# Delta stage of a hybrid decoder kernel: the next head's K slab made inside a head, the recurrence cut into pieces, small diagonal blocks inverted by substitution

## The diff under test

Heads no longer stand alone. The K slab of head h+1 is multiplied, convolved, normalised and scaled inside head h, so that a head begins with p1 and goes on with its Q slab. K of head 0 is made ahead of the loop.

The recurrence becomes a generator, `scan_steps`, of 19 pieces: u of a chunk, then s and o of it, and at the end the sample states. `woven` cuts a dense group after 9 and 18 of its 24 matmuls and puts a piece behind each part.

The 2 x 2 start and the levels for 2 and 4 are gone. In their place DVE inverts the 8 x 8 diagonal blocks: `gathered` collects their entries, `spread` and a matmul with the block pattern BO (`replicated`) lay them out for all rows, `substitute` solves them by forward substitution in 14 small instructions, and `expand` writes E. The scaling of the output moves from DVE to ACT, that of K by beta from POOL to DVE. Fewer masks are made at the start of the stage. The bank ring has three lists of slots: for the K of head 0, for heads 0 to 6 and for head 7.

```diff
+def order(nxt):
+    slots = thirds("p1") + dense(Q_) + [("rep", 0), ("rep", 1)] + dense(V_)[:2] + normed(Q_) + dense(V_)[2:]
+    if nxt:
+        slots += dense(K_)[:1] + thirds("e0") + dense(K_)[1:] + dense(Z_)[:1] + thirds("kt", "p2")
+        slots += dense(Z_)[1:2] + thirds("vt") + dense(Z_)[2:]
+    else:
+        slots += dense(Z_)[:1] + thirds("e0") + dense(Z_)[1:] + thirds("kt", "p2", "vt")
+    for l in range(LOW, LEVELS):
+        slots += [("z", l, t) for t in range(3)] + [("e", l, t) for t in range(3)]
+        slots += [("d", l, t) for t in range(3)] if l < LEVELS - 1 else []
+        slots += normed(K_) if nxt and l == LOW else []
+    return slots + thirds("wk")
...
+            def woven(h, j, g, wh, pos, steps):
+                for _ in group(h, j, g, wh, pos, (3, 6)):
+                    next(steps, None)
+                next(steps, None)
...
+            def scan_steps(h):
+                for c in range(NCH):
...
+                    SB.filled(ins, ("u", c))
+                    yield
+                    if c < NC:
+                        s = SB.claim(pe, h, ("s", c), ("u", c))[:, 0:P]
+                        SB.filled(pe.matmul(s, KD[:, a:a + L], U[c % 2][:], start=True, stop=True), ("s", c))
+                    o = SB.claim(pe, h, ("o", c), ("u", c))[:, 0:P]
+                    ins = pe.matmul(o, QKT[:, a:a + L], U[c % 2][:], start=True, stop=(c == 0))
...
+                    SB.filled(ins, ("o", c))
+                    yield
+                wait(pe, um, h, 1)
+                for i in range(2):
...
+            def replicated(h):
+                wait(pe, base, h, 3)
+                for i, (a, w) in enumerate(((0, 512), (512, NCH * S8 * S8 - 512))):
+                    bank = claim(h, ("rep", i))
+                    filled(pe.matmul(bank[:, 0:w], BO[:], REP8[:, a:a + w], start=True, stop=True), h, ("rep", i))
...
+            def turn(h, scan, nxt):
+                steps = scan_steps(h - 1) if scan else iter(())
+                wait(pe, kb, h, 1)
+                products(h, "p1", KN, KB)
+                for g in range(NG):
+                    woven(h, Q_, g, h, 1, steps)
+                replicated(h)
+                for g in range(2):
+                    woven(h, V_, g, h, 2, steps)
+                norm(h, h, Q_)
+                woven(h, V_, 2, h, 2, steps)
+                if nxt:
+                    woven(h, K_, 0, h, 3, steps)
+                else:
+                    woven(h, Z_, 0, h, 3, steps)
+                wait(pe, e0, h, 1)
+                turned(h, "e0", E)
+                for g in range(1, NG):
+                    whole(h, K_ if nxt else Z_, g, h, 3)
+                if scan:
+                    scan_turn(h - 1)
+                if nxt:
+                    whole(h, Z_, 0, h, 4)
+                turned(h, "kt", KN)
                 wait(pe, kn, h, 2)
-                wait(pe, kb, h, 1)
+                products(h, "p2", KN, QN)
+                if nxt:
+                    whole(h, Z_, 1, h, 4)
                 wait(pe, silus, h, 3)
...
+                turned(h, "vt", VS)
+                if nxt:
+                    whole(h, Z_, 2, h, 4)
+                for l in range(LOW, LEVELS):
+                    level(h, l)
+                    if nxt and l == LOW:
+                        norm(h, h + 1, K_)
...
+            def out_scale(h):
+                wait(act, onorm, h, 2)
+                SB.taken(act, h, ("o", NC))
+                for c in range(NCH):
+                    ins = act.activation(O[:, c * L:c * L + L], O[:, c * L:c * L + L], ACT.Copy, scale=rr[:, c:c + 1])
+                ins.then_inc(oscaled.sem, 1)
...
+                    wait(act, onorm, h - 1, 1)
+                    out_exps(h - 1)
+                exps(h, Q_)
+                if nxt:
+                    halo(h + 1, K_)
+                    copy_out(h, K_, 0)
+                if scan:
+                    out_scale(h - 1)
+                if nxt:
...
+                for l in range(LOW, LEVELS):
+                    for t in range(3):
+                        evict(h, ("e", l, t), E, parts(t))
+                    if l < LEVELS - 1:
                         for t in range(3):
-                            if n == "e" or l < LEVELS - 1:
-                                src = B.read(act, h, (n, l, t))
-                                w = parts(l, t) * L
-                                B.release(act.activation(third(dst, t)[:, 0:w], src[:, 0:w], ACT.Copy), (n, l, t))
+                            evict(h, ("d", l, t), DM, parts(t))
+                    if nxt and l == LOW:
+                        logs(h, K_)
+                    if nxt and l == LOW + 1:
+                        exps(h, K_)
+                    if nxt and l == LOW + 2:
+                        decays(h + 1)
...
+            def gathered(h):
+                for t in range(3):
+                    wait(dve, diag, h, 2 * t + 2)
+                dve.tensor_tensor(chunks(DM[:]), chunks(AT[:]), over_chunks(BM[:], NCH), ALU.mult).then_inc(base.sem, 1)
+                wait(dve, base, h, 1)
+                dve.tensor_reduce(G8[:].rearrange("p (c i) -> p c i", i=S8),
+                                  DM[:].rearrange("p (c b i) -> p c i b", b=NB8, i=S8), AX_X, ALU.add).then_inc(base.sem, 1)
+            def spread(h):
+                wait(dve, base, h, 2)
+                dve.tensor_tensor(REP8.rearrange("p (x k) -> p x k", k=S8), over_tokens(G8[:], S8),
+                                  over_chunks(I8[:], NCH * S8), ALU.mult).then_inc(base.sem, 1)
+            def substitute(h):
+                dve.tensor_copy(X8[:], over_chunks(I8[:], NCH)).then_inc(subst.sem, 1)
+                taken(dve, h, ("rep", 0))
+                taken(dve, h, ("rep", 1))
+                a = AR.rearrange("p (c i k) -> p c i k", i=S8, k=S8)
+                n = 1
+                for i in range(1, S8):
+                    wait(dve, subst, h, n)
+                    dve.tensor_tensor(PR[:, :, 0:i + 1], a[:, :, i, 0:i + 1], X8[:, :, 0:i + 1], ALU.mult).then_inc(subst.sem, 1)
+                    wait(dve, subst, h, n + 1)
+                    dve.tensor_reduce(X8[:, :, i], PR[:, :, 0:i + 1], AX_X, ALU.add).then_inc(subst.sem, 1)
+                    n += 2
+            def expand(h):
+                wait(dve, subst, h, 2 * S8 - 1)
+                for c in range(NCH):
+                    ins = dve.tensor_tensor(E[:, c * L:c * L + L].rearrange("p (b i) -> p b i", i=S8),
+                                            over_chunks(X8[:, c, :], NB8), BO[:].rearrange("p (b i) -> p b i", i=S8), ALU.mult)
+                ins.then_inc(e0.sem, 1)
...
+                lower(h)
+                if scan:
+                    state(h - 1, 0)
+                    state(h - 1, 1)
+                gathered(h)
+                if scan:
+                    state(h - 1, 2)
+                spread(h)
+                if scan:
+                    state(h - 1, 3)
+                split(h, 3, h, Q_)
+                if scan:
+                    state(h - 1, 4)
+                conv(h, Q_, 1)
+                conv(h, Q_, 2)
+                if scan:
+                    state(h - 1, 5)
+                conv(h, Q_, 3)
+                substitute(h)
+                if scan:
+                    state(h - 1, 6)
+                    state(h - 1, 7)
+                    sample_update(h - 1)
+                expand(h)
+                if nxt:
+                    split(h, 4, h, V_)
+                if scan:
+                    out_sums(h - 1)
+                for i in range(1, W):
+                    conv(h, V_, i)
+                if nxt:
+                    wait(dve, cv, h, 9)
+                    new_taps(h + 1)
+                if scan:
+                    sample_state(h - 1)
+                last_states(h)
+                unit(h, Q_, QN)
+                if nxt:
+                    split(h + 1, 1, h, K_)
+                if scan:
+                    out_gate(h - 1)
+                keys(h, scan)
+                scores(h)
+                if nxt:
+                    for i in range(1, W):
+                        conv(h + 1, K_, i)
+                values(h)
+                level(h, LOW)
+                if nxt:
+                    taken(dve, h, ("vt", 2))
+                    exponents(h + 1)
+                    split(h + 1, 2, h, Z_)
+                level(h, LOW + 1)
+                level(h, LOW + 2)
+                level(h, LOW + 3)
+                if nxt:
+                    unit(h + 1, K_, KN)
+                    scaled_k(h + 1)
+                masks(h)
```

## What the kernel has to compute

```
h = rmsnorm(x); proj = h @ w_in                      # K, Q, V and Z of a head: 128 columns each
cv = silu(causal_conv(q|k|v, 4 taps)); q, k = l2norm(q), l2norm(k)
g = -exp(a_log) * softplus(a + dt_bias); beta = sigmoid(beta)
per chunk:  A = I + strictly_lower((beta k) k^T * decay)       # unit lower triangular
            w_v, w_k = A^-1 (beta v), A^-1 (beta exp(gam) k)
            u = w_v - w_k S;  o = q_dec S + (q k^T * decay) u   # the recurrence over chunks
            S = g_last S + k_dec^T u
hb = head_rms(o) * g_norm_b * silu(z)
```

## Baseline

| | us |
|---|---|
| three timed runs | 3089.30, 3093.24, 3095.58 (median 3093.24) |
| the profiled execution's own time | 3093.2 |
| its span, first to last instruction | 3091.4 |
| delta stage, first dense matmul to the next stage's first | 148.84 to 1175.62 |
| PE busy in the whole span | 2760.7 (89%) |

### One profiled run, no edit

The page is one execution under the profiler, slowest core; times in us unless marked ns, Lnnn a source line. Parts: engine busy times, 40 slices in busy tenths (PEclk is TensorE's granted clock), DMA queues, the critical chain, the costliest instruction groups (busy, mean ns, idle before and its releaser), DMA issues. The chain is left out here.

```text
span 3091.4 us, 41856 instructions
## 1 busy us (share of the span) xinstructions
PE 2760.7 (89%) x16879; PEld 2645.4 (86%) x16879; DVE 1129.7 (37%) x1784; ACT 653.2 (21%) x1308; POOL 687.3 (22%) x369
## 2 busy tenths in 40 slices
PE   4399889898898978899895999999999999999997
PEld 3388878788797878788784999999999999999987
DVE  2352543524525340523525113155322313224444
ACT  3243443433434430111111000001100001001112
POOL 1240221212312112011002223234212121212431
PEclk7699999999999998999997999999999999999998
DMA  3111111011110103324215112121111111111211
GB/s 120 40 28 52 51 42 43 28 57 51 35 50 22 51 22 84 49 65 86 53 41 119 48 41 99 47 95 44 42 49 41 48 49 42 48 42 42 70 35 65
DMA packets 235742, 165.15 MB, mean 53 GB/s; under 512 B 23643, under 2 KB 222875, under 8 KB 235583
## 3 DMA queue, kind: packets, MB, share of 16 engines
q1 hardware_dynamic: 235638, 163.64, 19.0%
HBM read 135.84 MB, written 27.76 MB: 53 GB/s over the span
## 5 line engine op out<-in xcount | busy, mean ns | idle before, releaser
L216 POOL TENSOR_TENSOR t_w_lo<-t_w_raw,t_w_hi 128x1024 fp32r<-128x1024 f32 x112 | 270.0, 2411 | 943.2 <-DVE t_w_hi L211 943.2
L227 PE MATMUL bank<-t_rhi,t_w_lo 128*128 128x384 f32 (+1 forms) x1248 | 408.0, 327 | 2.0 <-issue 2.0
L227 PE MATMUL bank<-t_rhi,t_w_hi 128*128 128x384 f32 (+1 forms) x1248 | 407.8, 327 | 0.0
L227 PE MATMUL bank<-t_rlo,t_w_hi 128*128 128x384 f32 (+1 forms) x1248 | 407.5, 327 | 0.0
L227 PE MATMUL bank<-hhi,t_w_lo 128*128 128x384 f32 (+1 forms) x1224 | 399.6, 327 | 2.1 <-POOL t_w_lo L216 2.1
L227 PE MATMUL bank<-hhi,t_w_hi 128*128 128x384 f32 (+1 forms) x1224 | 399.8, 327 | 0.0
L227 PE MATMUL bank<-hlo,t_w_hi 128*128 128x384 f32 (+1 forms) x1224 | 399.6, 326 | 0.0
L227 PE MATMUL bank<-hhi,b_w_lo 128*128 128x384 f32 (+1 forms) x768 | 262.4, 342 | 17.0 <-POOL b_w_lo L216 12.1
L227 PE MATMUL bank<-hlo,b_w_hi 128*128 128x384 f32 (+1 forms) x768 | 254.9, 332 | 0.0
L227 PE MATMUL bank<-hhi,b_w_hi 128*128 128x384 f32 (+1 forms) x768 | 254.4, 331 | 0.0
L227 PEld LDWEIGHTS bank<-t_rhi,t_w_lo 128*128 128x128 f32 x1248 | 234.9, 188 | 2.6 <-issue 2.4
(11 more groups left out here) (368 smaller groups left out, 4637.8 us busy)
## 6 DMA issues: line engine op xcount, KB each, us to landing
b_w_raw<-in_w_in_dram SPq DMA_DIRECT2D x32, 512.0 KB, 3.9
t_w_raw<-in_w_up_dram SPq DMA_DIRECT2D x32, 512.0 KB, 3.9
t_w_raw<-in_w_down_dram SPq DMA_DIRECT2D x32, 512.0 KB, 3.7
a_w_raw<-in_w_in_dram SPq DMA_DIRECT2D x24, 512.0 KB, 3.9
t_w_raw<-in_w_in_dram SPq DMA_DIRECT2D x16, 512.0 KB, 3.7
b_gam<-ROWS_B SPq DMA_DIRECT2D x8, 576.0 KB, 4.2
b_eg<-ROWS_B SPq DMA_DIRECT2D x8, 576.0 KB, 5.8
b_kb<-ROWS_B SPq DMA_DIRECT2D x8, 576.0 KB, 6.8
```

Of the source, the lines that this page charges most:

```text
L216: pool.tensor_tensor(self.lo[j % 2][:, 0:kt, :], self.raw[j % self.rs][:, 0:kt, :], self.hi[j % 2][:, 0:kt, :], ALU.subtract).then_inc(sel ...
L227: ins = pe.matmul(out, a[:, k, :], b[:, k, :], start=(start and k == 0 and i == 0), stop=(stop and k == kt - 1 and i == 2))
```

## A guess before measuring

PE's work plus its waits were taken to bound a head: 100.5 us work and 1.0 waits, 101.5 against 126.24. With head 0, head 7 and tail, 1011.4 against 1175.6 gave 3093.2 - 164 = 2929 us, range 2900 to 2975.

## On the chip

New time over old: 0.9351, so faster.

The changed kernel took 2892.81 us (median of four runs, 2889.67 to 2895.41), the kernel before 3094.4 in the runs beside them. The ratio is 0.9351, with a 95% interval from 0.9335 to 0.9367. So it is faster by some 201 us, where 164 were forecast, and 2892.8 lies 7 us under the lower end of the range.

A forecast was written before the change was run, and what follows sets the result against it.

The forecast's parts named there:

- the wait for u: Rival, chance 0.12: ACT's copies of u queue behind its longer operations, the 3.2 us wait stays, giving 2956 us.
- The PE work of head 4 is 111.69: First term for a steady head: PE's 111.69 us busy in head 4 of the kernel before, taken as work.
- the returns: PE switching from float32 products back to dense matmuls, about ten times more often a head: 0.9 us more.
- Clock: Steady head: 3.8 us lost to slow clock, 1.7 of it at level 1; 1 of the other 2.1 taken back.
- State 6: Recurrence, DVE's state update behind the substitution: ready at 31.8 to 32.1, wanted by PE at 31.9; 0.5 us wait.
- Norm of Q: Steady head: SiLU and squares on ACT done near 33 against PE at 32.5, a wait of 0.5 us.
- Scaling of the output: Nine ACT instructions, about 2.7 us, finish before PE turns the output; the 2.54 us wait goes.
- the rival by the Trainium skill: Rival, chance 0.04: each ACT table load late by 1.4 us more, three near the path, seven heads: 2958 us.
- Head 0: First head: a chain from the K slab puts p1 at 182; 80.7 us of work and 3 more end it at 265.7.
- Head 7: Last head: no K slab or norm of K, 87.3 us, plus 4 for bank and store stalls: 91.3.
- no waits at all: Rival, chance 0.08: steady heads take 99 to 99.5 us and head 7 has no stall, giving 2900 to 2912.
- DVE late: Rival, chance 0.15: substitution and state updates on DVE delay the recurrence 3 to 9 us a head, giving 2950 to 2992.

## Afterwards

### Why the prediction was wrong, step by step

The direction and the mechanism held: PE bounds the stage, its waits were the time to be had, the pieces took away the wait for u, and the substitution two levels. The step that failed is the first of the sum, "The PE work of head 4 is 111.69", with the 100.5 us of work that came out of it. 111.69 was busy time, not work. Fifteen of seventeen waits went, and at about 0.28 us of busy time each they took 4.2 a head with them that the sum had left in. The table finds 4.0: 1.8 more than forecast around levels, transposes and p1, and 2.2 in recurrence and dense parts. Most of the rest of the 5.9 is the returns, which were given 0.9 and cost next to nothing, and 0.7 more of clock. The runs show the cost of a wait in the recurrence (3.1 came back with its waits) and ahead of p1 (0.25 to 0.41); that the 1.8 have the same cause is argued, no run put those waits back.

| term of a steady head | forecast | measured (by line) |
|---|---|---|
| levels 1 and 2 with their clock, and transposes and p1 in thirds between waits | -12.2 | -14.0 |
| recurrence and dense parts, same matmuls with more returns, clock left out | +0.9 | -2.2 |
| clock in them | -1.0 | -1.7 |
| replication | +1.05 | +1.00 |
| PE busy, from 111.7 | 100.5 | 94.7 |
| waits that stay | 1.0 | 2.1 |

- *Clock.* A window of before shows a granted clock of 0.75 at level 1, and there is one more stretch in head 4, at the start of the recurrence, that the forecast did not look at apart: 0.50 from 641.45 to 644.85. Each costs 1.7 us, 3.4 in all (the 3.8 came from a rounded 0.97). I took back 2.7; the clock was 1.00 in every looped head, so all of it came.
- *Returns.* By line the dense parts took 49.8 before, 1.0 of it slow clock, and 50.0 after, 1.2 more. That is no price: PE returns to the dense form 24 times in a head instead of 10, and each return moves 0.08 from the line ahead to the dense line, as shown above.
- *State 6.* Called a tie, and it is one, with 0.1 to spare. Both sides came earlier than forecast, DVE by 1.5 us and PE by 1.2.
- *Norm of Q*: 0.36 against 0.5. *Copy of u*: gone in the looped heads, 0.3 was left.
- *Scaling of the output.* Nine instructions on ACT in 2.73, as forecast. But a wait stayed at the turn, on the gate instead of the scaling; the forecast let the 2.54 go and named nothing that was late next. 1.72 came back.
- *Levels 8 on and wk*: no wait between them, 0.3 was left. *KB*: ready 0.56 ahead of p1 where 0.5 was forecast, and 1.0 to 1.2 a head once that is gone.
- *Table loads.* The next lines on ACT show SiLU 1.29 us behind the start of its load, and the activation ahead of the load ends at 582.72:

```profile
582.74 1.28 ACT L1169 ACT_TABLE_LOAD   x1
584.03 1.06 ACT L1169 ACTIVATE b_q<-b_cv 128x1024 f32<-128x1024 f32 x1
```

So a load costs its own length again, and the rival by the Trainium skill, "ScalarE: Activation LUTs", What ACT_TABLE_LOAD costs, is out for this kernel.

- *Head 0.* p1 came at 181.92 for a forecast of 182, by the chain as it was added up. That the end of head 0 came within 1.3 us is luck: its work, 80.7, is the 100.5, which was 5.9 too large, less a recurrence of 19.8, which was 6.1 too large (12.6 by line and 1.1 for the turn), since that too was a difference of busy times. *Head 7.* It idles 4.08 us where 5 were forecast (a stall of 4 and 1 of other waits); the other 3.6 of the 4.5 less are busy time as above. *Tail*: +0.5.

Of the rivals, "no waits at all" gave 2900 to 2912, and was too slow a floor as well: it too kept 99 us of work. DVE late, and the wait for u, did not happen. The pieces took 9.2 us a head, the substitution 9 and, with PE's loop as it is, 15. Each was undone alone, so that they need not add up. The rest of the 29.5 that a looped head lost, about 11 or 5, is left to the remaining order (K early, the scaling on ACT, KB on DVE). Of that only KB was undone by itself, so how it divides is not shown.

### What to carry to other kernels

Busy time of a stage with many short waits is not its work: look at the distance between starts with and without a wait, and take the difference off for each wait that goes. Time by line can move between neighbours, so add up the lines on both sides of a boundary before giving it a price. To find what is to spare, look for the matmul at which PE would wait, which can be an earlier one than that with the operand. A stage in which PE is full to the end has many places with a tenth to half a microsecond to spare, and moving a step by more than that, to whichever side, makes the next wait; put into a chain of other engines, PE's work only moves the wait. What is queued behind a rounding that waits for a buffer waits as well.

### What the runs showed of the hardware

A loop of 749 matmuls on PE stood still for 3.8 to 4.6 us, in two stops, at each jump back, which with the clock behind it cost 6 us a head in the mean; written out, it did not. A wait of 3.35 us was followed by a granted clock of 0.57 in one head and of 1.00 in the next head of the same loop; one of 2.1 was followed by half clock in five of six looped heads, and one of 1.72 in none of the changed kernel's. Going from a float32 product to a rounded dense matmul cost PE next to nothing: 0.40 us from the product's start to the second dense matmul's, where a product and a dense matmul take 0.22 and 0.17, each among its own kind.
